# The first stream's input through SyncE's queue, the first weights behind its second piece

**Profile.** One profiled execution on the slowest core, in us unless ns is written; L12 is line 12 of the kernel. 1 busy time (PEld: TensorE's weight loads), 2 busy tenths in 40 slices (PEclk: granted clock), 3 DMA queues, 4 the chain that ended last, 5 costly groups with the idle time before them and its releaser, 6 DMA issues.

```text
span 1535.5 us, 27118 instructions; the slowest of 8 cores (1530.7 to 1535.5 us)
## 1 busy us (share of the span) xinstructions
PE 1520.1 (99%) x8846; PEld 856.5 (56%) x8846; DVE 798.4 (52%) x1563; ACT 764.4 (50%) x1294; POOL 231.4 (15%) x441
## 2 busy tenths in 40 slices
PE   8999999999999999999999999999999999999998
PEld 5555555555555555555555555555555555555556
DVE  6422027886786665922236642056656895753124
ACT  4321146788854675612335431156767698552134
POOL 2011011101101111011101212121212121211120
PEclk9999999999999999999999999999999999999999
DMA  9699939876886686998976886565776455665463
GB/s 205 153 185 224 234 120 212 180 176 151 181 219 164 180 190 193 208 190 199 197 187 189 244 274 167 182 200 161 205 229 204 150 192 176 214 190 187 152 219 118
DMA packets 79898, 291.74 MB, mean 190 GB/s; under 512 B 8912, under 2 KB 9040, under 8 KB 79760
## 3 DMA queue, kind: packets, MB, share of 16 engines
q0 software_dynamic: 62480, 224.39, 59.5%
q1 hardware_dynamic: 17280, 65.61, 11.1%
HBM read 291.05 MB, written 61.30 MB: 229 GB/s over the span
## 4 chain that ended last, share of the span: by engine, by line
PE 95%; DMA 4%; issue 0%; POOL 0%; ACT 0%; DVEq 0%; DVE 0%; POOLq 0%; ACTq 0%; SPq 0%
PE P L726 95%; DMA wring<-wall 2%; DMA xs<-xin 1%; DMA wsc<-wring 1%; DMA wring<-wsc 0%; POOL wring L789 0%; ACT fp L740 0%; POOL xs L812 0%; DVEq L1286 0%; ACT qp L740 0%; DVE hy L744 0%; ACT big L740 0%; ACT hy L740 0%; POOLq L1280 0%; DVE big L744 0%
## 5 line engine op out<-in xcount | busy, mean ns | idle before, releaser
L726 PE MATMUL P<-hy,wring 128*128 128x416 bf16 (+2 forms) x6080 | 1089.7, 338 | 2.4 <-DMA wring<-wall 1.6
L726 PEld LDWEIGHTS P<-hy,wring 128*128 128x128 bf16 x6080 | 593.7, 98 | 474.1 <-issue 7.6
L740 ACT ACTIVATE fp<-P 128x416 f32<-128x416 f32 (+2 forms) x521 | 263.4, 514 | 600.9 <-PE P L726 579.1
L726 PE MATMUL P<-big,wring 128*128 128x416 bf16 (+3 forms) x2510 | 439.5, 331 | 1.0 <-DMA wring<-wsc 1.0
L744 DVE TENSOR_TENSOR big<-P,fp 128x416 bf16<-128x416 f32 (+1 forms) x255 | 148.6, 587 | 379.2 <-PE P L726 360.0
L726 PEld LDWEIGHTS P<-big,wring 128*128 128x128 bf16 x2510 | 241.5, 98 | 180.5 <-issue 1.8
L789 POOL DMA_DIRECT2D wring<-wsc x300 | 158.4, 528 | 802.0 <-PE P L726 770.4
L744 DVE TENSOR_TENSOR fp<-fp 128x416 f32<-128x416 f32 (+2 forms) x205 | 116.2, 570 | 176.6 <-ACT fp L740 170.2
L740 ACT ACT_TABLE_LOAD x119 | 152.7, 1283 | 35.6 <-PE P L726 31.7
L789 POOL DMA_DIRECT2D wring<-wall x127 | 67.4, 535 | 461.6 <-PE P L726 404.2
L758 DVE SCALAR_TENSOR_TENSOR fp<-P,par_sb,fp 128x416 f32<-128x416 f32 (+1 forms) x120 | 76.5, 644 | 5.8
(11 more groups left out here) (50 smaller groups left out, 435.9 us busy)
## 6 DMA issues: line engine op xcount, KB each, us to landing
wring<-wsc POOLq DMA_DIRECT2D x300, 512.0 KB, 4.9
wring<-wall POOLq DMA_DIRECT2D x109, 512.0 KB, 10.2
wsc<-wring SPq DMA_DIRECT2D x100, 512.0 KB, 8.6
yout<-big SPq DMA_DIRECT2D x6, 832.0 KB, 6.1
wring<-wall POOLq DMA_DIRECT2D x18, 256.0 KB, 5.6
xs<-xin SPq DMA_DIRECT2D x4, 832.0 KB, 7.9
xs<-xin POOLq DMA_DIRECT2D x7, 416.0 KB, 13.6
xs<-xin POOLq DMA_DIRECT2D x2, 832.0 KB, 35.4
```

Of the source, the lines that this page charges most:

```text
L726: ins = e.matmul(o, ev(lhs_list[k]), ev(rhs_list[k]), start=(start and k == 0), stop=(stop and k == nk - 1))
L740: return S.op("act", lambda e: e.activation(out=ev(out), in_=ev(in_), func=func, **kw), reads, writes, dur, tbl=TBL.get(func), prio=prio)
```

**Old kernel.**

| | before |
|---|---|
| time, median of 3 (us) | 1537.76 (1537.5 to 1539.52) |
| profiled execution (us) | 1537.04 |
| its span, slowest core (us) | 1535.5 |
| spans of the 8 cores (us) | 1530.7 to 1535.5 |
| TensorE busy (us) | 1520.1 (99%) |
| VectorE, ScalarE, GpSimd busy (us) | 798.4, 764.4, 231.4 |
| granted clock of TensorE | 0.997 to 0.999 of full |
| moved by the transfer engines | 291.74 MB, 190 GB/s |

**Reference program.**

```python
def _layer(x, buf_a, buf_b, h0, p):
    x = x + 0.5 * _rmsnorm(_swiglu(_rmsnorm(x, p['g_ffn1_pre']), p['w_ffn1_gate'], p['w_ffn1_up'], p['w_ffn1_down']), p['g_ffn1_post'])
    m, nba, nbb, hl = _mixer(_rmsnorm(x, p['g_mix_pre']), buf_a, buf_b, h0, p)
    x = x + _rmsnorm(m, p['g_mix_post'])
    x = x + 0.5 * _rmsnorm(_swiglu(_rmsnorm(x, p['g_ffn2_pre']), p['w_ffn2_gate'], p['w_ffn2_up'], p['w_ffn2_down']), p['g_ffn2_post'])
    return x, nba, nbb, hl

def _swiglu(x, w_gate, w_up, w_down):
    return (jax.nn.silu(x @ w_gate) * (x @ w_up)) @ w_down
```

**Change tried.** All four pieces of stream 0's input are issued by SyncE. Every weight unit of the first group, the first six too, waits until block 2 of that input, which is in its second piece, has landed; before, only units from the seventh on waited, for block 0. The input of stream 1 waits for the same block; its place, behind four units, is as before (the new table puts all four pieces before the fifth unit). All five tables of priorities have new numbers.

```diff
-X1_UNIT = 3
+X1_AT = (4, 4, 4, 4)
+GATE_K = 2
...
 LAGS = [
-     165.1, -32.66, -42.72, -334.5, 128.28, 739.43, -59.92, -39.12, -7.44, -481.51, -22.87, -485.17, -132.25, -28.82, 255.75, 171.25,
...
+     195.1, 74.84, 107.03, -207.21, 66.97, 826.51, -126.67, -160.92, -222.84, -431.75, -92.68, -692.49, -377.15, 10.5, 287.65, 12.96,
...
-CLASSES = {"first": (0, -254.74),
-           "load": (0, 96.85),
-           "out": (0, -39.18),
-           "post": (1, -47.52),
-           "pre": (1, -99.13),
-           "weights": (2, -19.73),
-           "work": (0, 54.75)}
+CLASSES = {"first": (0, -226.72),
+           "load": (0, 86.71),
+           "out": (0, -34.84),
+           "post": (1, -28.12),
+           "pre": (1, -134.82),
+           "weights": (2, -49.41),
+           "work": (0, 59.87)}
...
             S.dma("pool", lambda e: e.dma_start(out=v[0:n](), in_=rows(src, off, n)),
-                  ([R_xs(STREAMS[0], 0)] if u >= HEAD else []) if g == 0 else [("wl", g - 1, min(u + 40, NUNITS - 1))] if cast else [("wsc", u)], [v, ("wl", g, u)],
+                  ([R_xs(STREAMS[0], GATE_K)]) if g == 0 else [("wl", g - 1, min(u + 40, NUNITS - 1))] if cast else [("wsc", u)], [v, ("wl", g, u)],
                   n * 128 * (4 if cast else 2), cast=cast, line=STRICT)
...
-        def load_x(st, eng, after):
+        def load_x(st, eng, after, pieces=None):
             step = XSTEP[st.i]
             for k0 in range(0, KC, step):
+                if pieces is not None and k0 // step not in pieces:
+                    continue
...
-        first(-999.0, load_x, STREAMS[0], ["sp", "pool", "pool", "pool"], [])
+        first(-999.0, load_x, STREAMS[0], ["sp"], [])
         head = []
         for u in range(HEAD):
-            if u == X1_UNIT + 1:
-                first(-998.0 + u, load_x, STREAMS[1], ["pool"], [])
+            first(-998.0 + u, load_x, STREAMS[1], ["pool"], [R_xs(STREAMS[0], GATE_K)], [i for i, a in enumerate(X1_AT) if a == u])
             head.append(first(-998.0 + u, issue_unit, 0, u))
```

**Estimate beforehand.** The prediction took TensorE to bound the kernel (busy 1520.1 of 1535.5 us), with mainly the head able to give time. It summed 1537.8 - 1.5 (head transfers), order at zero, to 1536.3 us, within 1533.4 to 1539.4.

**Outcome.** The kernel needs nearly the same time, 0.32% more.

| | before | after |
|---|---|---|
| time, median of 8 (us) | 1537.81 | 1543.14 |
| ratio, 95% interval | | 1.0032 [1.0020, 1.0043] |
| span of the profiled execution's slowest core (us) | 1535.5 | 1541.0 |
| spans of the 8 cores (us) | 1530.7 to 1535.5 | 1534.4 to 1541.0 |
| TensorE busy on that core (us) | 1520.1 | 1522.3 |

The kernel became slower by 0.32%, some 5 us; the forecast was 1.5 us faster, and the time lies above the range. In two of the eight executions after, one die ran at a lower clock; such executions are left out of all ratios here.

The account below looks back on a forecast made before the run.

Parts of the forecast that it names:

- the re-timed order: Whole kernel, chiefly the middle: new instruction order on the engines, put at zero.
- The step that failed: Middle of the kernel: the new instruction order costs or gains zero, since there is hardly any idle time to remove.
- fuller queues: First microseconds: first stream at the best early rate through one queue saves about 1.5 us, which reaches the end.
- 2.5 us won on the input: Kernel start: first stream alone on the transfer engines at 329 GB/s, last piece near 9 us, 2.5 us earlier.
- 3.5 us lost on the weights: Kernel start: weights, and the second stream's input with them, issued some 3.5 us later.
- The rival named in the forecast: Start and middle: late weights plus waits from a worse order give 1541.5 us; no own chance, any slower result 0.13.
- any slowdown: Whole kernel: a slower result, chance 0.13, beside 0.62 for within 0.2% and 0.25 for faster by over 0.2%.
- Its half on the order: Middle of the kernel: a worse order adds waits there; no separate size, part of 1541.5 us.
- Its half on the head: Kernel start: weights issued near 7 us keep their 12.6 us landing time; first product waits until 17 to 20 us.

Follow-up runs that it names:

- the new order alone: Changed kernel's instruction order held, three first-stream pieces back in GpSimd's queue, weights not waiting for the second piece, against the kernel before: 1.0026 [1.0015, 1.0036], about 4.0 us.
- the new head alone: Kernel before, instruction order held, first stream's four pieces in SyncE's queue, first weights and second stream's input waiting for its second piece: 1.0017 [1.0006, 1.0027], about 2.6 us.
- the gate alone: Kernel before, order and queues held, first weights and second stream's input made to wait for the first stream's second piece: 1.0008 [0.9998, 1.0018].
- the queue alone: Kernel before, order held, first stream's four pieces moved to SyncE's queue, weights not waiting for its second piece: 1.0036 [1.0020, 1.0052], some 5.5 us.

**Why the forecast was wrong.**

The forecast was 1536.3 us, 1.5 us faster; measured was 1543.14 against 1537.81 us, a ratio of 1.0032 [1.0020, 1.0043].

**The main cause is the re-timed order, which the forecast had put at zero.** With the new order alone, under the old head, the kernel took 1.0026 [1.0015, 1.0036] of the time before, about 4.0 us. The step that failed put the order at zero because the middle has hardly any idle time to remove. That bounds what a new order can give, not what it can cost: a TensorE that is busy 99% of the time can hardly become busier, but it can become idle. Most of the loss has an address. From 1240 to 1300 us, where the last stream's mixer runs, TensorE of the slowest core issues 316 products instead of 340, 24 of the 35 that it is behind at 1500 us. Near 1250 us it waits about 2 us and, some 25 us on, another 0.5 to 0.9 us for VectorE, on all eight cores of the changed kernel; the order before has neither wait on any. On some cores the clock falls to its lower level (1.2 GHz) behind the first wait, and 16 products take 4.66 instead of 2.97 us. VectorE is busy 18.8 to 19.6 of 20 us there (1240 to 1260 us) in both kernels. Cutting the one wait by moving two VectorE instructions shortened it from 2.04 to 0.94 us and brought 1.22 us back 3 us later; the time stayed (1.0034 [1.0021, 1.0047] beside 1.0030 [1.0018, 1.0041] unedited). So this one swap does not mend it. That the loss lies in how the order spreads VectorE's work against TensorE's over the whole stretch fits all runs, but no other order was run there to show it, and which of the new table values bring this order about was not tried.

**The head was given the wrong sign.** Forecast: 1.5 us gained by fuller queues. With the new head alone, in the old order, the kernel took 1.0017 [1.0006, 1.0027], about 2.6 us more; by 27 us its slowest core had issued 167 products where the kernel before had issued 181, about 2.5 us. The forecast set 2.5 us won on the input against 3.5 us lost on the weights and called the sum a gain of 1.5 us, with no working between them. Three terms were off:

- The first stream was to be in near 9 us, 2.5 us earlier, by the best early slice of 329 GB/s. Its last piece was used at 10.44 instead of 11.64 us on the slowest core, 1.2 us earlier: alone on the engines it got 307, 214, 200 and 282 GB/s, no better than the mix before.
- The weights were to be issued some 3.5 us later. It was 5.1 us (8.43 instead of 3.32 us), since they wait for the second piece, which landed only at about 7.8 us.
- Fuller queues were taken as the effect, and the gate thins them out. It waits for a landing, and then issue and the way to the first bytes pass with little left in flight: from 9 to 12 us the share of the transfer engines was 0.41 on the slowest core with the new head alone, against 1.08 before. ScalarE got the second stream's input at 23.44 instead of 22.47 us. That this gap is what costs the 2.6 us is argued and not shown: with the gate alone the share fell as well, to 0.15 to 0.91 on the eight cores, and the time was not told from no change.

**The rival named in the forecast came near the time, in part by luck**: weights that keep their landing time and so come late, plus waits in the middle, 1541.5 us. Its half on the order was right, though it named no stretch, and the chance given to any slowdown (0.13) was too small. Its half on the head was wrong: the weights did not keep their landing time of 12.6 us (median) but took 8.1, and the first product did not wait until 17 to 20 us but started at 13.79 instead of 13.53.

The two losses, 4.0 and 2.6 us, add to more than the 5 us measured. Their intervals allow it, and the slowest core need not be the same one in each run. Beside the new order the new head adds only 0.0004 to 0.0006 (1.0030 and 1.0032 in two measurements, against 1.0026), which is inside the intervals.

Which half of the head does it: the queue alone, without the gate, was worst (1.0036 [1.0020, 1.0052]), as the input then shares the engines with weights issued from 1.56 us and its last piece is used only at 17.6 us; behind that late start TensorE's granted clock was 0.61 to 0.68 from 13.5 to 27 us on cores 0 to 3, where it was 1.00 before. The gate alone, under the old queues, was not told from no change (1.0008 [0.9998, 1.0018]). Gate and queue together lie at 1.0017: the gate repairs about half of what the queue breaks, and gains nothing beyond the old arrangement.

**What to carry to other kernels.**

Where TensorE is 99% busy, a newly computed order has next to nothing to win and several microseconds to lose. Look first at the stretches where a second engine is nearly full too (here VectorE, 18.8 to 19.6 of 20 us from 1240 us on): there the new order opened waits, and the one local swap that was tried only moved them. A gate on a landing leaves the transfer engines partly idle until the next bytes come, so see that enough is still in flight behind it; what the gap costs was not told from nothing here. To judge a change of data movement in a scheduled kernel, hold the instruction order and move the transfers alone.

**What the runs showed of the hardware.**

Two queues share the transfer engines: with the input in SyncE's queue and the weights in GpSimd's from 1.56 us on, the input's second piece was used at 11.63 us, against 7.51 when its pieces stood ahead of the weights in GpSimd's own queue (core 2 of both). The Trainium skill's page "DMA: Bandwidth & Descriptors", section "Queues, rings and completion order", says that each engine takes turns between the queues that have work; the 11.63 us agree with it.

```profile
7.51 0.99 ACT L740 ACTIVATE qp<-xs 128x416 bf16<-128x416 f32 x2 [1.33 <-DMA xs<-xin]
```

```profile
11.63 0.99 ACT L749 ACTIVATE qp<-xs 128x416 bf16<-128x416 f32 x2 [6.43 <-DMA xs<-xin]
```

The same wait does not always cost the clock: behind the wait near 1250 us, in one execution of the changed kernel, 16 products took 4.66 us on core 5 (wait 2.04 us) and 2.97 on core 1 (wait 2.04 us). The first of these lines:

```profile
1254.37 4.66 PE L727 MATMUL P<-hy,wring 128*128 128x416 bf16 x16 [2.04 <-DVE fp L745]
```
